# First gate in rounded upper and lower parts beside the attention, h kept in parts, late modulation chunks in halves

**Trace summary.** How to read it: one execution, slowest core, us unless ns; L and a number is a source line. 1 busy time by engine, 2 the same in 40 slices (tenths; PEclk the granted TensorE clock), 3 DMA queues, 4 the chain that set the end, 5 groups by cost and what they waited for, 6 DMA issues and landing times.

```text
span 1078.4 us, 18748 instructions
## 1 busy us (share of the span) xinstructions
PE 1026.4 (95%) x7675; PEld 590.0 (55%) x7675; DVE 665.4 (62%) x1132; ACT 326.0 (30%) x501; POOL 169.3 (16%) x220
## 2 busy tenths in 40 slices
PE   3899999999999999999999899999999999999995
PEld 1578577765556677777886344444434444444332
DVE  2478769355447543217627777777777777776666
ACT  3352462375553234336443110111111111101114
POOL 0100000233330101335700211111111000111003
PEclk9899999999999999999999999999999999999998
DMA  9666403203421004216327999999999999999994
GB/s 341 255 221 216 169 1 125 92 18 124 143 73 53 3 4 131 71 56 255 159 100 290 409 415 418 420 420 421 420 420 420 419 420 421 419 420 420 421 421 188
DMA packets 69717, 275.28 MB, mean 255 GB/s; under 512 B 9726, under 2 KB 19240, under 8 KB 45082
## 3 DMA queue, kind: packets, MB, share of 16 engines
q1 hardware_dynamic: 62976, 263.87, 61.8%
q10 hardware_dynamic: 2218, 6.52, 1.6%
q0 software_dynamic: 4464, 4.02, 1.1%
HBM read 282.42 MB, written 4.21 MB: 266 GB/s over the span
## 4 chain that ended last, share of the span: by engine, by line
PE 55%; SPq 14%; DVE 14%; DMA 8%; ACT 5%; issue 2%; POOL 1%; DVEq 0%; ACTq 0%
PE ps L2220 13%; SPq L479 9%; PE ps L2239 7%; PE ps L2204 4%; DMA ring<-in_w_in 3%; PE ps L1884 3%; SPq L483 3%; DMA arena<-in_w_up 3%; PE ps L1865 2%; PE ps L2198 2%; DMA arena<-in_w_mod 2%; PE ps L1873 2%; PE ps L1985 1%; PE ps L1866 1%; PE ps L1867 1%
## 5 line engine op out<-in xcount | busy, mean ns | idle before, releaser
L1550 DVE TENSOR_TENSOR arena<-arena,ps 128x1024 f32<-128x1024 f32 x124 | 145.3, 1212 | 38.6 <-PE ps L2204 38.6
L2220 PE MATMUL ps<-arena 128*64 128x512 f32 x672 | 152.6, 596 | 2.7 <-DMA arena<-in_w_up 2.4
L2220 PEld LDWEIGHTS ps<-arena 128*64 128x64 f32 x672 | 46.8, 137 | 95.1 <-issue 92.2
L1058 ACT ACTIVATE results<-ps,ST 64x512 fp32r<-64x512 f32 x64 | 43.7, 683 | 179.8 <-PE ps L2239 179.4
L2220 PE MATMUL ps<-ring,arena 128*64 128x512 f32 x352 | 79.8, 596 | 2.7 <-DVE arena L1508 1.4
L1051 ACT ACTIVATE arena<-ps 128x256 f32<-128x256 f32 x32 | 12.3, 384 | 218.9 <-PE ps L2220 218.9
L1726 PE MATMUL ps<-h_upper,w_upper 128*128 128x512 f32 (+1 forms) x184 | 73.9, 402 | 4.6 <-POOL h_lower_first L607 4.2
L2239 PE MATMUL ps<-arena 128*64 128x512 f32 x336 | 76.7, 598 | 0.0
L1560 DVE SCALAR_TENSOR_TENSOR results<-ps,ST,results 64x512 fp32r<-64x512 f32 x64 | 48.0, 750 | 44.7 <-ACT results L1058 44.2
L2204 PE MATMUL ps<-results,back 128*128 128x512 f32 x248 | 73.9, 419 | 0.0
L1728 PE MATMUL ps<-h_upper,w_lower 128*128 128x512 f32 (+1 forms) x184 | 72.4, 394 | 0.0
(11 more groups left out here) (426 smaller groups left out, 1868.1 us busy)
## 6 DMA issues: line engine op xcount, KB each, us to landing
arena<-in_w_up SPq DMA_DIRECT2D x84, 1024.0 KB, 24.7
ring<-in_w_up SPq DMA_DIRECT2D x44, 1024.0 KB, 24.1
ring<-in_w_down SPq DMA_DIRECT2D x11, 2048.0 KB, 25.5
arena<-in_w_down SPq DMA_DIRECT2D x11, 2048.0 KB, 26.6
arena<-in_w_down SPq DMA_DIRECT2D x20, 1024.0 KB, 24.4
ring<-in_w_mod SPq DMA_DIRECT2D x6, 2048.0 KB, 9.0
arena<-in_w_mod SPq DMA_DIRECT2D x6, 2048.0 KB, 9.8
ring<-in_w_in SPq DMA_DIRECT2D x6, 2048.0 KB, 8.2
```

What stands on the lines that cost most here:

```text
L1550: TT(two_banks(acc[:, t, :]), two_banks(acc[:, t, :]), ps[:, BACK_BANK[t]:BACK_BANK[t] + 2, :], ALU.add).then_inc(back_added, 1)
L2220: last = mm(ps[64 * hf:64 * hf + 64, UP_BANK, :].rearrange("p (m n) -> p m n", m=2), hgT[:, k, :], up_pair(u, k)[:, :, 256 * hf:256 * hf + ...
```

**Old kernel.**

| what | number |
|---|---|
| median of 3 runs | 1080.02 us (1079.77 to 1081.62) |
| the profiled execution: its own time, its span | 1080.52 us, 1078.4 us |
| PE, DVE, ACT, POOL busy, share of the span | 95%, 62%, 30%, 16% |
| 246 to 271 us, the attention's second pair: PE, DVE, ACT, POOL busy | 24.52, 11.78, 14.36, 8.11 us |
| granted TensorE clock in that stretch | 1.00 |
| softplus (L1253) and lower part (L1256), VectorE, 128x1280, mean | 1492 ns, 1513 ns |
| exponential of the sums (L850), ScalarE, 128x1280, mean | 1239 ns |
| rounding copy (L921), ScalarE, 128x1024, median | 1052 ns |
| modulation step (L1116), VectorE, 128x512, mean | 766 ns (0.80 from start to start) |
| DMA rate in the full slices between 215 and 322 us | 341 to 363 GB/s |

**Task.**

```python
mod = silu(c) @ w_mod + b_mod              # 6 x 1024; sh1, sc1 early, the others late
sh1, sc1, gt1, sh2, sc2, gt2 = split(mod, 6)
h = rmsnorm(x, g0) * (1 + sc1) + sh1       # [512, 1024]
p = h @ w_in                               # q, k, v | rwkv columns | gate_logits [512, 2048]
# attention, 8 heads of 64, for a block of queries and the keys s < t:
z = q @ k.T / 8
log_keep = where(strict, log_sigmoid(-z), 0)
later = reverse_cumsum(log_keep) - log_keep
y_sb += where(strict, exp(log_sigmoid(z) + later), 0) @ v
g_sb, g_rw = split(sigmoid(gate_logits + gate_bias), 2)
merged = g_sb * (y_sb @ w_o_sb) + g_rw * (rwkv7(...) @ w_o_rw)
x = x + gt1 * rmsnorm(merged @ w_out, g1)
x = x + gt2 * rmsnorm(moe(rmsnorm(x, g2) * (1 + sc2) + sh2), g3)
```

**Patch.** The GS products are made of three products of parts: ScalarE rounds each weight tile (`gs_upper`), VectorE makes its lower part (`gs_lower`), and TensorE takes h from its parts. So hT is no longer added up, and the later copies that cut it again are gone; the last two lower tiles of h are copied aside once. Tiles of the second gate product of a pair that go ahead of the sums: four instead of two. The last four modulation chunks are loaded in halves of 1 MB, both halves into the same place; VectorE takes half A at the start of a pair and half B at its end.

```diff
-        FILL_ATT = 2
+        FILL_ATT = 4
+        mod_half = [(mv[:, 4 * h:4 * h + 4, 512 * j:512 * j + 512], 2048) for j in range(8, 12) for h in range(2)]
-                        ("AV", *win(COL_V, W), 1), ("MOD8", *mod[8], 2), ("GS0", *gate_q[0], 3), ("GS1", *gate_q[1], 4),
-                        ("MOD9", *mod[9], 2), ("GS2", *gate_q[2], 3), ("MOD10", *mod[10], 2), ("GS3", *gate_q[3], 4),
-                        ("MOD11", *mod[11], 2),
+                        ("AV", *win(COL_V, W), 1), ("MOD8A", *mod_half[0], 2), ("GS0", *gate_q[0], 3), ("GS1", *gate_q[1], 4),
+                        ("MOD8B", *mod_half[1], 2), ("MOD9A", *mod_half[2], 2), ("GS2", *gate_q[2], 3),
+                        ("MOD9B", *mod_half[3], 2), ("MOD10A", *mod_half[4], 2), ("GS3", *gate_q[3], 4),
+                        ("MOD10B", *mod_half[5], 2), ("MOD11A", *mod_half[6], 2), ("MOD11B", *mod_half[7], 2),
...
+                if name[-1] in "AB":
+                    return dve_chunk, 2 * int(name[3:-1]) - 12 + (1 if name[-1] == "A" else 2)
...
+        def gs_parts(n):
+            hi = w_lo2[:, 2048 + 1024 * (n % 2):3072 + 1024 * (n % 2)].rearrange("p (k n) -> p k n", k=KD)
+            cols = slice(P * (n % 2), P * (n % 2) + P)
+            low = w_lo1[:, 2048 * (n // 2 % 2):2048 * (n // 2 % 2) + 2048].rearrange("p (k n) -> p k n", k=KD)
+            return hi, low[:, :, cols], chunk(f"GS{n // 2}", KD)[:, :, cols]
+        h_lo_saved = w_lo2[:, 2048:3072].rearrange("p (k t) -> p k t", k=2)
...
-            pool.wait_ge(pa_done, N_RW + 6 * FT)
-            for k in range(KD):
-                nc.gpsimd.tensor_tensor(hT[:, k, :], h_hi[:, k, :].bitcast(F32), h_lo[k].bitcast(F32), ALU.add).then_inc(h_split[0], 1)
...
+            def gs_upper(n):
+                hi, lo, whole_ = gs_parts(n)
+                if n % 2 == 0:
+                    arrived(act, f"GS{n // 2}")
+                if n >= 2:
+                    act.wait_ge(mix_done, n - 1)
+                A(hi, whole_, ACT.Copy).then_inc(w_rounded, 1)
+            gs_upper(0)
+            gs_upper(1)
             for p in range(NH // 2):
                 log_term(2 * p)
                 log_term(2 * p + 1)
                 if p >= 1:
                     values_out(p - 1)
                 round_term(2 * p)
-                gate_out(2 * p)
+                if p < NH // 2 - 1:
+                    gate_out(2 * p)
                 round_term(2 * p + 1)
                 weights_out(2 * p)
                 weights_out(2 * p + 1)
-                gate_out(2 * p + 1)
+                if p < NH // 2 - 1:
+                    gs_upper(2 * p + 2)
+                    gate_out(2 * p + 1)
+                    gs_upper(2 * p + 3)
+            act.wait_ge(mix_done, KD - 1)
+            link(A(h_lo_saved, h_lo_last[:, :, :], ACT.Copy))
+            act.wait_ge(mix_done, KD)
+            gate_out(KD - 2)
+            gate_out(KD - 1)
             values_out(NH // 2 - 1)
...
-                    if n // FT < 3:
-                        at = slice(2 * (n // FT), 2 * (n // FT) + 2)
-                        A(h_hi[:, at, :], hT[:, at, :], ACT.Copy)
-            act.wait_ge(dve_chunk, 8)
+            act.wait_ge(dve_chunk, 12)
             act.wait_ge(sb_gated, KD)
-            A(h_kept[:, :, :], hT[:, 6:KD, :], ACT.Copy).then_inc(h_rounded, 1)
+            A(h_kept[:, :, :], h_lo_saved, ACT.Copy).then_inc(h_rounded, 1)
...
-            act.wait_ge(h_split[1], KD // 2 + 1)
-            A(h_hi[:, 6:KD, :], hT[:, 6:KD, :], ACT.Copy).then_inc(h_rounded, 1)
...
+            def gs_lower(n):
+                hi, lo, whole_ = gs_parts(n)
+                dve.wait_ge(w_rounded, N_UNITS + n + 1)
+                TT(lo, whole_, hi.bitcast(F32), ALU.subtract).then_inc(w_split, 1)
+            gs_lower(0)
+            gs_lower(1)
             for p in range(NH // 2):
+                late_steps(NH // 2 + p, range(0, 4))
                 ...
-                late_chunk(NH // 2 + p)
+                if p < NH // 2 - 1:
+                    gs_lower(2 * p + 2)
+                late_steps(NH // 2 + p, range(4, KD))
+                if p < NH // 2 - 1:
+                    gs_lower(2 * p + 3)
...
-            dve.wait_ge(h_rounded, KD + 1)
-            TT(h_kept[:, :, :], hT[:, 6:KD, :], h_kept[:, :, :].bitcast(F32), ALU.subtract).then_inc(h_split[1], 1)
...
-                w = chunk(f"{branch}{n // 2}", KD)
+                hi, lo, _whole = gs_parts(n)
                 for k in ks:
-                    last = mm(ps[:, bank, :], w[:, k, P * (n % 2):P * (n % 2) + P], hT[:, k, :], start=(k == 0), stop=(k == KD - 1))
+                    mm(ps[:, bank, :], hi[:, k, :], h_hi[:, k, :], start=(k == 0), stop=False)
+                    mm(ps[:, bank, :], hi[:, k, :], h_lo[k], start=False, stop=False)
+                    last = mm(ps[:, bank, :], lo[:, k, :], h_hi[:, k, :], start=False, stop=(k == KD - 1))
...
-                if p == 0:
-                    pe.wait_ge(h_split[0], KD // 2 + KD)
                 gate("GS", 2 * p, range(KD), 7)
                 ahead = FILL_ATT + (3 if p == 0 else 0)
                 gate("GS", 2 * p + 1, range(ahead), 6)
```

More of the change, by code:

```diff
@@ L407, in build @@
         GATE_HALVES = 2 * KD
-        W_ROUNDED, W_SPLIT, H_SPLIT, H_ROUNDED = N_UNITS + GATE_HALVES, N_UNITS + GATE_HALVES + FT, KD // 2 + 1 + FT, KD + 2 + FT
+        N_SPLIT = N_UNITS + KD
+        W_ROUNDED, W_SPLIT, H_SPLIT, H_ROUNDED = N_SPLIT + GATE_HALVES, N_SPLIT + GATE_HALVES + FT, KD // 2 + FT, KD + 1 + FT
         def gate_split(i):
-            return N_UNITS + i + 1 + (0 if i < GATE_HALVES - 2 else 1)
+            return N_SPLIT + i + 1 + (0 if i < GATE_HALVES - 2 else 1)
         def orw_split(k):
-            return N_UNITS + GATE_HALVES + k + (1 if k else -1)
+            return N_SPLIT + GATE_HALVES + k + (1 if k else -1)
         def used_by(n):
@@ L635, in gate_lower @@
                 hi, lo, whole_ = gate_half(i)
-                pool.wait_ge(w_rounded, N_UNITS + i + 1)
+                pool.wait_ge(w_rounded, N_SPLIT + i + 1)
                 nc.gpsimd.tensor_tensor(lo, whole_, hi.bitcast(F32), ALU.subtract).then_inc(w_split, 1)
-            pool.wait_ge(w_split, N_UNITS + 2)
+            pool.wait_ge(w_split, N_SPLIT + 2)
             for i in range(2, GATE_HALVES - 2):
@@ L651, in _ @@
                 nc.gpsimd.tensor_copy(orw_hi[k], whole_k).then_inc(h_split[0], 1)
-                pool.wait_ge(h_split[0], KD // 2 + KD + k + 1)
+                pool.wait_ge(h_split[0], KD // 2 + k + 1)
                 nc.gpsimd.tensor_tensor(orw_lo[k], whole_k, orw_hi[k].bitcast(F32), ALU.subtract).then_inc(w_split, 1)
@@ L1107, in late_steps @@
             def late_steps(j, ks):
-                acc, src = acc_l[j], chunk(f"MOD{4 + j}", KD)
-                if ks[0] == 0:
-                    arrived(dve, f"MOD{4 + j}")
+                name = f"MOD{4 + j}" + ("" if j < 4 else "AB"[ks[0] // 4])
+                acc, src = acc_l[j], chunk(name, KD if j < 4 else 4)
+                if ks[0] == 0 or j >= 4:
+                    arrived(dve, name)
                 for k in ks:
+                    row = src[:, k if j < 4 else k % 4, :]
                     if k == 0:
-                        ins = TS(acc, src[:, k, :], V("silc", 0), None, ALU.mult)
+                        ins = TS(acc, row, V("silc", 0), None, ALU.mult)
                     else:
-                        ins = STT(acc, src[:, k, :], V("silc", k), acc, ALU.mult, ALU.add)
+                        ins = STT(acc, row, V("silc", k), acc, ALU.mult, ALU.add)
                     link(ins)
+                if ks[-1] == KD - 1 or j >= 4:
+                    nc.vector.engine_nop().then_inc(dve_chunk, 1)
                 if ks[-1] == KD - 1:
-                    nc.vector.engine_nop().then_inc(dve_chunk, 1)
                     nc.vector.engine_nop().then_inc(lacc_ready, 1)
-            def late_chunk(j):
-                late_steps(j, range(KD))
             def weight_lower(n):
@@ L1320, in _ @@
                                           ps[:, 6 + n % 2, :].rearrange("p (c t) -> p c t", c=NCH)).then_inc(invt_evac, 1)
-            dve.wait_ge(h_rounded, KD + 1)
-            TT(h_kept[:, :, :], hT[:, 6:KD, :], h_kept[:, :, :].bitcast(F32), ALU.subtract).then_inc(h_split[1], 1)
             for i in range(2):
                 hi, lo, whole_ = gate_half(i)
-                dve.wait_ge(w_rounded, N_UNITS + i + 1)
+                dve.wait_ge(w_rounded, N_SPLIT + i + 1)
                 TT(lo, whole_, hi.bitcast(F32), ALU.subtract).then_inc(w_split, 1)
@@ L1362, in _ @@
             for f in range(FT):
-                dve.wait_ge(h_rounded, KD + 2 + f + 1)
+                dve.wait_ge(h_rounded, KD + 1 + f + 1)
                 TT(y_lo[:, f, :], S4(s_y)[:, f, :], y_hi[f].bitcast(F32), ALU.subtract).then_inc(h_split[1], 1)
@@ L1849, in gate @@
                 if ks[0] == 0:
-                    arrived(pe, f"{branch}{n // 2}")
+                    if branch == "GS":
```

(5 more changed lines are left out.)

**Effect.** Slower: a run takes 0.98% more time than it did.

| what | before | after |
|---|---|---|
| median | 1080.55 us (1079.77 to 1081.62, 4 runs) | 1091.34 us (1090.18 to 1091.96, 4 runs) |
| ratio to before, 95% interval | | 1.0098 (1.008 to 1.0115) |
| span of the profiled execution | 1078.4 us | 1088.4 us |

A forecast was written before the change was run, and what follows sets the result against it. Softplus-to-sums chains, held by VectorE's wait for half A, set pairs of 28.2 us. The attention loses about 10.5 us, 1 to 2 come back from copies: +9, 1088.5 us, range 1081.5 to 1094.5.

The forecast's parts named there:

- TensorE's gain: Gate products in attention pairs: three rounded in 0.68 us against 0.867, 3.0 us less TensorE work a pair.
- Half B ends 4.0 us into the next pair: VectorE, end of a pair: half B's steps end about 6.7 us behind the sums, 4.0 into the next pair.
- Landing of half A, 1 MB, 6.0 us: Load of half A once half B leaves its place: 6.0 us, then four steps of 2.8; softplus at about 12.8.
- From softplus to first sums, 1.5 + 5.2 us: Attention pair, from softplus at 12.8 us until the first head's sums: 1.5 + 5.2 us.
- Both heads' sums, 3.0 + 3.0 us: TensorE, sums of a pair's two heads: 3.0 us each, then 2.7 for the gate's rest; pair of 28.2 us.
- 1 to 2 us back from the copies that fall away: Later copies of h, mostly beside TensorE's work: their removal is allowed 1 to 2 us of gain.
- its terms for the attention: Pair 0 gains about 0.5 us; pair 1 loses 4.4, pairs 2 and 3 3.1 each, a last evacuation 0.7.
- The strongest way to the other side: A halves land before the softplus is ready; three pairs keep 2.5 us, pair 0 its 0.5: 1072 us; faster 0.13.

**Why the prediction was right, and where it was off.**

The prediction was 1088.5 us against 1080, slower; measured were 1091.34 against 1080.55. The main cause of the 10.8 us: VectorE waits for half A of a modulation chunk ahead of the softplus, in pairs 1 to 3 of the attention. Half A can only be loaded into the place that half B leaves, lands 5.1 to 5.4 us later and needs four more steps, so the softplus began 12 to 14 us behind the scores instead of 6.5. With half A taken behind the pair's lower parts (and the second gate tile's subtraction moved ahead of half B) the kernel took 1075.4 us, 16 us less; with only the three loads of half A left out, the same steps running on the data of the half before, 1074.2.

Step by step:

- **TensorE's gain.** Three rounded products at 0.68 us for one plain product at 0.867, 3.0 us less of TensorE's work a pair, and a pair of 22.6 us if nothing else waits: right. With half A moved a pair took 22.7 us where it had been 25.1.
- **Half B ends 4.0 us into the next pair.** Right as a mechanism: ScalarE rounds the next tile behind the sums' exponential, VectorE waits for that, then takes half B. It ended 3.8 us behind the scores in pairs 2 and 3, and 5.2 in pair 1, for which the forecast had counted 1.3 us more than for the others.
- **Landing of half A, 1 MB, 6.0 us.** Too long: 5.1 to 5.4 us. The softplus was forecast at 12.8 us and came at 12.3 and 11.9 in pairs 2 and 3.
- **From softplus to first sums, 1.5 + 5.2 us.** Too long by 1.2: the diagonal mask took 1.03 us, not 2.2. In these pairs VectorE waited or ran a softplus, with one input in PSUM, beside the mask, where before the change it made a lower part from two inputs in SBUF. From the first softplus to the sums it was 5.5 us (256.40 to 261.87).
- **Both heads' sums, 3.0 + 3.0 us.** This step failed. The forecast took the products at full clock, though by its own numbers TensorE stands idle ahead of them. The clock was granted at 0.50 behind 5.3 us of idle time, and the sums took 8.4, 7.3 and 7.3 us: 5.0 us more in three pairs. With that idle time filled by repeated products the sums took 5.75 us, and the pairs were 4.8 us shorter together, for a kernel 3.0 us faster (1088.32 us).
- **1 to 2 us back from the copies that fall away.** Not there. From the last values product until the load of the second gate's first weights it was 98.8 us both before and after, and from that gate's first product to the end 652.0 and 651.8. The weights landed in 6.7 us where it had been 5.6, which lost 1.1. Of the other kernels with the first gate in parts, the one with half A moved and the one without its loads had 6.7 and 6.8 there, but the one with TensorE's idle time filled had 5.3, so the gate in parts does not by itself bring the longer landing; its cause stays open.

So the mechanism was right, but that the size came out so near is partly luck. The forecast had some 2 us too much for the landings, 3.6 too much for the mask and 5.0 too little for the clock, and these nearly cancel: its terms for the attention (0.5 gained, then 4.4, 3.1, 3.1 and 0.7 lost) add up to 10.8 us, where it says about 10.5, and measured from the first scores to the last values product were 10.15. The allowance of 1 to 2 us that did not come made the whole 10.8 instead of 8.5. The strongest way to the other side, 1072 us or 8 less if half A never holds the softplus, came near: without the hold 1075.4 and 1074.2, 5.8 and 7.0 less than the kernel before in the same series (1081.22).

The two parts of the change are not harmful each for itself: halves alone in the kernel before took 1080.09 us, ratio 0.9989 (0.9978 to 1.0), though VectorE waited 5.1 us for half A there too; and the whole change is worth some 6 us once half A is out of the softplus's way. Together as changed they cost 10.8 us. By the traces the reason is that the parts put a wait for ScalarE ahead of half B: with halves alone half B was done 5 us ahead of the next pair's scores, after the change 3.8 to 5.2 us behind them.

**What to carry to other kernels.**

When two buffers become one place that is filled twice, write down when the last reader leaves and when the next reader sits in its engine's queue: the landing time counts only if the second comes within it, and then it stops everything queued behind it, here a softplus with nothing to do with the load. Put such a reader at the point of its engine's order with the most slack, behind the critical step and not ahead of it. And where a change makes TensorE wait for some microseconds, price the work behind the wait at the lower clock too: here 5.0 us in three waits of 3.5 to 5.3 us.

**What the runs showed of the hardware that was not expected.**

The mask on GpSimd (four tiles of 128x128) took 1.03 us or over twice that, by what VectorE did beside it. GpSimd's timeline of the kernel before, pair 2:

```profile
277.58 1.03 POOL L616 TENSOR_SCALAR_AFFINE_SELECT arena<-arena 128x128 f32<-128x128 f32 x4 [9.85 <-DVE arena L1253]
281.32 2.28 POOL L616 TENSOR_SCALAR_AFFINE_SELECT arena<-arena 128x128 f32<-128x128 f32 x4 [2.71 <-DVE arena L1253]
287.34 2.79 POOL L616 TENSOR_SCALAR_AFFINE_SELECT arena<-arena 128x128 f32<-128x128 f32 x4 [3.74 <-ACT arena L850]
```

and VectorE's beside it:

```profile
281.40 1.55 DVE L1256 TENSOR_TENSOR sp_parts<-arena,sp_parts 128x1280 fp32r<-128x1280 f32 x1
...
286.87 5.56 DVE L1116 SCALAR_TENSOR_TENSOR arena<-ring,par,arena 128x512 f32<-128x512 f32 x7
```

Spans on GpSimd are rough. With VectorE idle (277.58) the mask took 1.03 us, and as long beside the softplus, which reads PSUM and SBUF (257.96 in the changed kernel); beside a subtraction or modulation steps, with both input tensors in SBUF, it took 2.28 and 2.79. The Trainium skill, "SBUF — State Buffer", section "Who interferes with whom", says that a VectorE instruction with two SBUF inputs contends with a GpSimd instruction that reads SBUF; these rows agree.

The mask is four instructions with a median of 0.30 us, and the longer time was not spread over them. Of those that began at 281.32 the second alone took 1.54 us, from 281.57 to 283.11, just behind the end of the subtraction at 282.95; the other two took their usual time, until 283.60. The Trainium skill, "SBUF — State Buffer", section "SBUF: two separate sides", says that of two such instructions the one that starts first holds the ports for its whole length and the other waits. For the mask these rows agree: one of its instructions waited through the subtraction. VectorE lost little: the subtraction took 1.55 us, and 1.49 where GpSimd was idle (284.94).
